# Keys and values of the window attention for 192 tokens in two products of 128 and 64 moving columns instead of one of 256

### What does this kernel compute?

```python
proj = x @ w_in[l]                                   # x: 1024 tokens x 1024
qa, ka, va, qb, kb, vb, cb, cc, cu = jnp.split(proj, SPLIT_POINTS, axis=-1)
y_a = window_sink_attention(qa, ka, va, sink[l])     # ka, va: 2 heads of 64, 128 columns each
y_b = differential_attention(qb, kb, vb, lam, subln_g[l], lambda_init)
y_c = short_gated_conv(cb, cc, cu, conv_w[l])
# gates, branch projections, output projection, layer norm, SwiGLU feed-forward, layer norm
```

### What was edited?

In the step `kva` each product of 256 moving columns (256 tokens) becomes two, of 128 columns (the core's own tokens) and of 64 (the chunk before them), with the same stationary tile. The loop over the contraction is now inside the loop over the two groups of tokens, so each of the four sums is finished before the next begins. The step has 96 products instead of 48 and moves 192 tokens instead of 256. The last 64 columns of each half of `pair[1]` are no longer written, and nobody reads them. Waits, copies and transfers are as before.

```diff
                     pe.wait_ge(gated, 2)
                     for n in range(2):
-                        for kt in range(KT):
-                            cols = slice(2 * PART * kt + PART * n, 2 * PART * kt + PART * n + PART)
-                            ins = three(pair[1][:, 2 * PART * n:2 * PART * n + 2 * PART], w_high[:, cols], w_low[:, cols],
-                                        x_hi[:, 0:2, kt, :], x_lo[:, 0:2, kt, :], kt == 0, kt == KT - 1)
+                        for j, tokens in enumerate((OWN, A_KEYS - OWN)):
+                            at = 2 * PART * n + OWN * j
+                            for kt in range(KT):
+                                cols = slice(2 * PART * kt + PART * n, 2 * PART * kt + PART * n + PART)
+                                ins = three(pair[1][:, at:at + tokens], w_high[:, cols], w_low[:, cols],
+                                            x_hi[:, j, kt, 0:tokens], x_lo[:, j, kt, 0:tokens], kt == 0, kt == KT - 1)
                     ins.then_inc(block_used, 1)
```

### What does the profiler show before the change?

One profiled execution on the slowest core, in us unless ns is written; L12 is line 12 of the kernel. 1 busy time (PEld: TensorE's weight loads), 2 busy tenths in 40 slices (PEclk: granted clock), 3 DMA queues, 4 the chain that ended last, 5 costly groups with the idle time before them and its releaser, 6 DMA issues.

```text
span 339.9 us, 4698 instructions; the slowest of 8 cores (336.2 to 339.9 us)
## 1 busy us (share of the span) xinstructions
PE 324.4 (95%) x1849; PEld 279.9 (82%) x1849; DVE 236.8 (70%) x325; ACT 206.3 (61%) x299; POOL 3.1 (1%) x14
## 2 busy tenths in 40 slices
PE   8799999999999999999999999998999999998891
PEld 4699999888988888888899998896888888876671
DVE  0126739689683257767972737897899987798785
ACT  0304659767657135876775668784997776766710
POOL 3000000000000000000000000000000000000000
PEclk9799999999999999999999999999999999999997
DMA  7999995999930030333655738999999999999401
GB/s 188 303 342 361 296 319 196 330 321 336 344 134 0 2 123 0 125 123 123 250 213 195 253 146 291 329 325 332 344 340 344 344 338 343 341 314 333 134 0 62
DMA packets 12287, 81.07 MB, mean 238 GB/s; under 512 B 1501, under 2 KB 1502, under 8 KB 3050
## 3 DMA queue, kind: packets, MB, share of 16 engines
q1 hardware_dynamic: 11978, 80.25, 70.0%
q10 hardware_dynamic: 288, 0.53, 0.7%
HBM read 80.26 MB, written 0.52 MB: 238 GB/s over the span
## 4 chain that ended last, share of the span: by engine, by line
PE 85%; DMA 8%; DVE 4%; issue 1%; ACT 0%; ACTq 0%; DVEq 0%
PE pair L1373 23%; PE pair L1375 22%; PE pair L1374 22%; PE pair L1439 6%; DMA raw<-weights 5%; PE pair L1413 3%; DMA xc<-x_conv 3%; PE pair L1598 2%; DVE w_lo L1130 2%; PE pair L1576 1%; PE pair L1573 1%; PE pair L1535 1%; PE pair L1387 1%; PE pair L1392 1%; PE pair L1388 1%
## 5 line engine op out<-in xcount | busy, mean ns | idle before, releaser
L1130 DVE TENSOR_TENSOR w_lo<-raw,w_hi 128x1024 fp32r<-128x1024 f32 (+1 forms) x116 | 133.0, 1199 | 27.3 <-ACT w_hi L889 26.9
L889 ACT ACTIVATE w_hi<-raw 128x1024 fp32r<-128x1024 f32 (+1 forms) x116 | 113.9, 1037 | 19.9 <-DMA raw<-weights 19.3
L1374 PE MATMUL pair<-w_lo,x_hi 128*128 128x512 f32 (+1 forms) x272 | 92.3, 339 | 0.0
L1373 PE MATMUL pair<-w_hi,x_hi 128*128 128x256 f32 (+1 forms) x252 | 85.3, 338 | 0.0
L1375 PE MATMUL pair<-w_hi,x_lo 128*128 128x256 f32 (+1 forms) x252 | 84.6, 336 | 0.0
L1374 PEld LDWEIGHTS pair<-w_lo,x_hi 128*128 128x128 f32 x272 | 51.6, 190 | 5.6
L1375 PEld LDWEIGHTS pair<-w_hi,x_lo 128*128 128x128 f32 x252 | 47.8, 190 | 4.9
L1373 PEld LDWEIGHTS pair<-w_hi,x_hi 128*128 128x128 f32 x252 | 47.8, 190 | 4.8 <-issue 0.2
L1373 PE MATMUL pair<-x_hi,w_hi 128*128 128x512 f32 (+1 forms) x80 | 29.9, 374 | 0.0
L1375 PE MATMUL pair<-x_hi,w_lo 128*128 128x512 f32 (+1 forms) x80 | 29.5, 369 | 0.0
L1374 PE MATMUL pair<-x_lo,w_hi 128*128 128x512 f32 (+1 forms) x80 | 29.4, 368 | 0.0
(11 more groups left out here) (203 smaller groups left out, 418.7 us busy)
## 6 DMA issues: line engine op xcount, KB each, us to landing
raw<-weights SPq DMA_DIRECT2D x69, 1024.0 KB, 11.9
x_raw<-x_all SPq DMA_DIRECT2D x3, 1024.0 KB, 22.5
norm_in<-norms SPq DMA_DIRECT2D x4, 512.0 KB, 13.8
raw<-weights SPq DMA_DIRECT2D x2, 512.0 KB, 7.7
xc<-x_conv ACTq DMA_DIRECT2D x2, 260.0 KB, 8.0
x_raw<-x_all SPq DMA_DIRECT2D x1, 512.0 KB, 16.8
x_res<-x_own SPq DMA_DIRECT2D x1, 512.0 KB, 7.1
out<-y SPq DMA_DIRECT2D x2, 256.0 KB, 2.2
```

The costliest lines, as they stand in the source:

```text
L889: act.activation(hi[:, cols], raw[slot(b)][:, cols], ACT.Copy).then_inc(split_hi, 1)
L1130: dve.tensor_tensor(w_lo[slot(b)][:, cols], raw[slot(b)][:, cols], f32(hi[:, cols]), ALU.subtract)\
L1373: pe.matmul(sums, stat_hi, mov_hi, start=first, stop=False)
L1374: pe.matmul(sums, stat_hi, mov_lo, start=False, stop=False)
```

### How long did it take before?

| | before |
|---|---|
| time, median of 3 runs | 344.68 us (343.23 to 344.98) |
| the profiled execution's own time | 342.69 us |
| its span on the slowest core, and over the cores | 339.9 us; 336.2 to 339.9 us |
| granted TensorE clock, over the cores | 0.989 to 0.997 of full speed |
| TensorE busy | 324.4 us, 95% of the span, 1849 matmul records |
| TensorE weight loads busy | 279.9 us, 82% |
| VectorE busy | 236.8 us, 70% |
| ScalarE busy | 206.3 us, 61% |
| chain that ended last | TensorE 85%, DMA 8%, VectorE 4% |
| read from HBM | 80.26 MB |

### What was expected?

The prediction took TensorE as the bound from 85 to 250 us. Its sum was 344.7 before, plus 4.9 for the step, minus 0.3 given back, 349.3 us; it forecast 349.5 us, range 347.5 to 356.0.

### What happened to the run time?

Slower: a run takes 3.0% more time than it did.

| | before | changed |
|---|---|---|
| time, median of 4 runs each | 344.14 us (343.23 to 344.98) | 354.78 us (353.59 to 355.18) |
| ratio, 95% interval | 1 | 1.0304 (1.0263 to 1.0345) |
| spans of the cores in the profiled execution | 336.2 to 339.9 us | 342.7 to 351.7 us |
| granted TensorE clock, over the cores | 0.989 to 0.997 | 0.969 to 0.991 |

The change costs 10.6 us. The kernel has 48 matmuls and 48 weight loads more, as the diff says, and every other engine has as many instructions as before. Two later executions, in which cores of one die ran at a mean clock of 0.85 to 0.93 (one of the kernel before, 363.99 us, and one with 128 columns in both groups, 377.54 us), are left out of every ratio and median. The page of the changed kernel, its slowest core (core 7): the busy times, and the granted clock in 40 slices of 8.8 us.

The account below looks back on a forecast made before the run.

Parts of the forecast that it names:

- That the step lies open on the path: TensorE, busy throughout the stretch holding step `kva`, pays the step's added 4.9 us in full, unless later waits return some.
- The half microsecond that the waits for w_lo might have given back: Behind the step, a later TensorE leaves the splits more time, perhaps returning half a microsecond; the sum takes 0.3 us off.
- The pace of a narrow product: In step `kva`, 96 products at 0.111 us each, most likely set by the weight load: 10.7 us, 4.9 us more.
- The step that failed: TensorE at full granted clock, 2.4 GHz, in the stretch with step `kva`; the sum has no term for a slower clock.
- The rival that gave 354.6 us: Narrow rounded-format products cost four cycles per column, 0.22 us for 128 columns: step 16 us; chance one in three.
- The rival to the other side: In step `kva`, loads hide behind products and only columns count: step 5.1 us, kernel 344 us; no chance given.

### Why was the prediction right in its range and missed half of the cost?

**The main cause.** The change costs 10.6 us (344.14 to 354.78 us), in two parts. Splitting each product of 256 moving columns into 128 and 64 doubles the loads of the 128x128 stationary tile, and each load takes longer than its product's columns. That is 4.5 us: with 96 products of 128 columns, the same loads and no fall of the clock, the kernel is slower by 1.31% (0.89 to 1.73%). With 64 columns in half of the products TensorE's granted clock also falls from 2.4 to 1.2 GHz, on seven of eight cores during the step and on core 0 right behind it. That is the rest, about 6 us: the kernel with 128 columns in all 96 products differs from the changed one in nothing but those columns, its clock stayed full on all cores, and it took 1.31% more than before instead of 3.04%.

**That the step lies open on the path** was right. TensorE was busy for all of it, and the part of the kernel behind it took as long as before (241.8 us in the mean of the cores, both times). Only its words that no wait is listed from 85 to 250 us were not quite so: TensorE is busy for 164.03 of these 165 us and waits twice for VectorE's `x`, 1.0 us in all, but not before 117 us, so the argument stands. The half microsecond that the waits for w_lo might have given back did not come: 2.8 and 2.5 us.

**The pace of a narrow product** was right. It was taken from plain float32 products of 64 and 128 columns, 0.110 and 0.112 us, and forecast 10.7 us for the step. The step took 10.7 us on core 0, where the clock held, and 10.75 us on all cores with 128 columns in both groups. That the load sets this pace was only inferred then. It is shown now: with half of the stationary columns and the same moving ones the pace was 0.06 us. The Trainium skill, in TensorE: Matmul & The Clock Gate, section "LDWEIGHTS (loading the stationary operand)", gives a load as its number of columns divided by 1.2, in ns, which is an estimate of 107 ns for 128 columns and 53 for 64. The traces agree with that to 4 and 12%: 0.111 and 0.06 us from start to start at full clock.

**The step that failed** is the clock. The prediction read a granted clock of 1.00 from the stretch before and carried it into a step made of other work. It named no way in which the change itself could bring the clock down. TensorE did not idle and its busy share was the same, but the granted clock of core 7 was 0.50 from 92.1 to 99.6 us, and the same 64-column products started every 0.213 us instead of every 0.111. The number of products and loads was not the reason: with each 256-column product issued twice, 96 in all, the clock stayed at 1.00 on all cores in that step, and the kernel took only 1.37% more than before. What the clock asks for is not known from these runs; they show that in or right behind this step it fell in the three kernels that moved 64 columns at a time past a full stationary tile there, and in none of the others. The same page of the Trainium skill names idle gaps between bursts as what takes throughput away in mid-kernel, in "Why this matters for your kernels". By that rule alone no fall was due here; the traces show one without a gap, so for this kernel the rule is not enough, and the measurement decides.

**The rival that gave 354.6 us** hit the time and was wrong. It held that a narrow product in the rounded format costs four cycles for each column, so 0.22 us for 128 columns. The rows that it was drawn from already spoke against it: plain float32 products of 64 columns leave two records of 0.110 us, as long as those of 128 columns, so what they cost did not go with the columns. The traces show 0.111 us for 128 columns at full clock, and 0.06 us with a smaller stationary tile. The loss is about equal only because seven cores ran part of the step at half the clock. A total that agrees does not confirm a mechanism; the pace of one row in the timeline would have refuted this one.

**The rival to the other side**, that loads hide behind the products and only columns count, fails on the same rows: 64 columns took as long as 128 and as 192.

**The point and the range.** The forecast was 349.5 us within 347.5 to 356.0. The point is what a kernel without the fall of the clock takes, 4.5 to 4.7 us above before in the two kernels that had the loads and kept the clock. The upper end held the result by luck: it was set for a reason that is not the true one.

**What stays open.** Why the clock falls, and how the fall depends on the mix. With only the keys narrow it fell on five of eight cores and the kernel lost 2.6 us, less than the 4.0 us by which the step grew on four of those five. With 64 columns in every product it fell on all eight, at 354.8 us in a single run. The moment of the fall differs from core to core in the same program, from 4.9 us into the step to never. The change also finishes one sum before the next begins. That order alone does not bring the clock down, since the kernel with 128 columns in both groups has it too; whether alternating 128 and 64 columns would keep the clock was not tried.

### What carries over to other kernels?

Count a product by the larger of its stationary load and its moving columns: here 128 stationary four-byte columns cost 0.111 us, so 64, 128 and 192 moving columns cost the same, and splitting a product of 256 to save a quarter of the columns nearly doubled the step, from 5.8 to 10.7 us, before the clock fell at all. Before making products narrower, ask what TensorE's granted clock will do, and after it compare the pace of the same instruction in two places of the timeline, since the busy share hides a halved clock. A product that is split anyway is better not made as narrow as it could be: 128 columns in both parts cost 1.31%, 128 and 64 cost 3.04%. If the work must be cut, cut the columns within one product rather than adding loads: the step with 192 columns in one product took 5.4 instead of 5.8 us.

### What did the hardware show that was not expected?

- The granted clock fell from 2.4 to 1.2 GHz with TensorE busy without a gap, during rows of 128- and 64-column products, 4.9 to 7.2 us after the first of them on seven cores. It fell in the same way with 64 columns alone (3.2 to 6.3 us, eight cores) and not at all with 128 columns alone.
- The load follows the granted clock: the narrow products started every 0.111 us at 2.4 GHz and every 0.213 us at 1.2 GHz.
- The slow stretch reaches past its cause. On core 0 the step ran at full clock, and the 8.3 us behind it at 0.79, which cost 1.6 us more there. With only the keys narrow, it fell on three cores about 0.6 us after the narrow products had given way to those of 256 columns, and these then started every 0.213 us instead of 0.12.
- More columns moved took less time: 96 products of 256 columns ended at 348.9 us, 96 of 128 and 64 at 354.8 us.
